# V in one sweep of 512 columns, chunks as halves of the contraction, and the key stage moved right behind Q

**Trace summary.** The page is one execution under the profiler, slowest core; times in us unless marked ns, Lnnn a source line. Parts: engine busy times, 40 slices in busy tenths (PEclk is TensorE's granted clock), DMA queues, the critical chain, the costliest instruction groups (busy, mean ns, idle before and its releaser), DMA issues.

```text
span 642.4 us, 5989 instructions; the slowest of 8 cores (627.1 to 642.4 us)
## 1 busy us (share of the span) xinstructions
PE 514.6 (80%) x2122; PEld 333.8 (52%) x2122; DVE 349.0 (54%) x812; ACT 195.7 (30%) x392; POOL 122.4 (19%) x133
## 2 busy tenths in 40 slices
PE   1998999999799998698667775777577667868795
PEld 1998898788798988543223332233222222323331
DVE  3944303467756575896655565565555564333444
ACT  3546852245553322332031021121121122110123
POOL 0000000000000051154232333234224222322300
PEclk9887999999888897799787878878989787887899
DMA  8999172046997859999999999999999999999994
GB/s 235 324 231 326 48 263 99 34 147 203 312 365 219 326 181 327 365 305 329 347 342 338 332 326 336 340 339 333 336 331 337 332 335 337 340 335 331 336 338 175
DMA packets 28398, 185.23 MB, mean 288 GB/s; under 512 B 3536, under 2 KB 3920, under 8 KB 7632
## 3 DMA queue, kind: packets, MB, share of 16 engines
q0 software_dynamic: 18576, 134.23, 61.7%
q1 hardware_dynamic: 9792, 50.61, 24.2%
HBM read 184.30 MB, written 0.52 MB: 288 GB/s over the span
## 4 chain that ended last, share of the span: by engine, by line
DMA 44%; PE 42%; DVE 8%; issue 3%; ACT 3%; SPq 0%; POOL 0%; DVEq 0%; POOLq 0%; ACTq 0%
DMA expert_rows<-experts,expert 39%; PE banks L732 14%; PE banks L182 6%; PE banks L184 6%; PE banks L183 6%; PE banks L487 5%; DMA w_raw<-weights 4%; DVE expert_rows L1206 3%; PE banks L467 2%; DVE w_lo L937 2%; PE banks L459 1%; DMA diff_tab<-diff_bias 1%; DVE x_gained L991 1%; ACT w_hi L742 1%; DVE xT L937 1%
## 5 line engine op out<-in xcount | busy, mean ns | idle before, releaser
L732 PE MATMUL banks<-expert_rows,diag 128*128 128x512 f32 x512 | 273.4, 695 | 98.2 <-ACT diag L912 98.2
L732 PEld LDWEIGHTS banks<-expert_rows,diag 128*128 128x128 f32 x512 | 111.3, 224 | 259.7 <-issue 134.0
L1206 DVE CUSTOM_DVE_ANT_0 expert_rows<-expert_rows,banks 128x1024 f32<-128x1024 f32 x128 | 155.4, 1219 | 155.4 <-DMA expert_rows<-experts,expert 155.1
L442 POOL DMA_INDIRECT expert_rows<-experts,expert x127 | 120.3, 948 | 485.5 <-PE banks L732 229.4
L182 PE MATMUL banks<-w_hi,xT 128*128 128x256 f32 x240 | 74.1, 309 | 17.9 <-DVE w_lo L937 15.7
L906 ACT ACTIVATE act<-hidden,rstd_sb 128x4 f32<-128x4 f32 (+2 forms) x39 | 11.5, 296 | 226.6 <-DVE hidden L1206 226.6
L937 DVE TENSOR_TENSOR w_lo<-w_raw,w_hi 128x2048 fp32r<-128x2048 f32 (+1 forms) x22 | 48.3, 2193 | 51.3 <-ACT w_hi L742 51.3
L183 PE MATMUL banks<-w_lo,xT 128*128 128x256 f32 x240 | 71.9, 300 | 0.0
L184 PE MATMUL banks<-w_hi,xT 128*128 128x256 f32 x240 | 71.8, 299 | 0.0
L912 ACT ACTIVATE diag<-ident_sb,act_w 128x128 f32<-128x128 f32 x128 | 41.9, 391 | 69.8 <-DVE act_w L1211 68.1
L182 PEld LDWEIGHTS banks<-w_hi,xT 128*128 128x128 f32 x240 | 50.5, 210 | 19.4 <-issue 13.8
(11 more groups left out here) (188 smaller groups left out, 447.7 us busy)
## 6 DMA issues: line engine op xcount, KB each, us to landing
w_raw<-weights SPq DMA_DIRECT2D x32, 1024.0 KB, 10.8
x_gained<-x_turned SPq DMA_DIRECT2D x8, 512.0 KB, 12.5
x_raw<-x_rows SPq DMA_DIRECT2D x8, 512.0 KB, 14.5
diff_tab<-diff_bias SPq DMA_DIRECT2D x4, 512.0 KB, 7.7
expert_rows<-experts,expert POOLq DMA_INDIRECT x127, 27.4
w_raw<-weights SPq DMA_DIRECT2D x2, 512.0 KB, 9.9
swa_tab<-swa_bias SPq DMA_DIRECT2D x1, 1024.0 KB, 17.1
gate_bias_sb<-gate_bias SPq DMA_DIRECT2D x1, 1024.0 KB, 6.4
```

Source lines behind the costliest of these rows:

```text
L442: eng.indirect_dma_start(rows[j % ROWS][:, :], None, experts, bass.IndirectOffsetOnAxis(expert[:, j:j + 1], 0)).then_inc(row_in[j % ROWS], 16)
L732: last = nc.tensor.matmul(bank[:, 2 + b, :], diag[j % DIAGS][:, :], rows[j % ROWS][:, D + b * 512:D + (b + 1) * 512], start=False, stop=j ...
L1206: nc.vector.tensor_tensor_reduce(out=u, in0=u, in1=x_ps, scale=1.0, scalar=0.0, op0=ALU.mult, op1=ALU.add, accum_out=hidden[:, j:j + 1]).t ...
```

**Old kernel.**

| what | value |
|---|---|
| time, median of 3 runs | 635.04 us (633.71 to 636.02) |
| the profiled execution: span of its slowest core | 642.4 us (the 8 cores: 627.1 to 642.4 us) |
| TensorE matmul / weight load busy | 514.6 us (80%) / 333.8 us (52%) |
| VectorE / ScalarE / GpSimd busy | 349.0 us (54%) / 195.7 us (30%) / 122.4 us (19%) |
| DMA | 185.23 MB, mean 288 GB/s |
| chain that ended last | DMA 44%, TensorE 42%, VectorE 8%, issue 3%, ScalarE 3% |
| of it: gather of expert rows | 39% |
| matmuls of V, Q, gates and window keys, 128x256 | 3 lines of 240, 309, 300 and 299 ns each |
| matmuls of the keys, 128x512 | 3 lines of 64, 400, 391 and 390 ns each |

**Task.**

```python
proj = rms_norm(x, norm_mix_g) @ w_in           # split into qa, ka, va, qb, kb, vb, gate
ya = sliding_window_sink_attention(qa, ka, va, sinks) @ w_up_a
yb = differential_attention(qb, kb, vb, lam, subln_g) @ w_up_b
x = x + (sigmoid(g)[:, 0] * ya + sigmoid(g)[:, 1] * yb) @ w_out
xn2 = rms_norm(x, norm_ffn_g)
q = (xn2 @ wq).reshape(128, 8, 2, 128)          # 8 heads, two halves
best, experts = top16_of_product_keys(q, subkeys)
act = gelu(xn2 . u[experts]) * softmax(best)    # 16 experts of each head
y = rms_norm(x + sum(act * v[experts]), norm_final_g)
```

**Patch.** V is computed in one sweep with 512 columns. Its weights come as two chunks that each hold half of the 1024 rows of all 512 columns, in place of all rows of 256 columns, and the chunks of Q, gates and output product are cut the same way. A product of 512 columns then sums over two chunks. The first four x tiles come in halves too, and the first weight chunk comes in three pieces, the first of them on the DMA queue of ScalarE. The eight sums of V take all eight banks. The key stage follows Q and the window keys directly, and the window attention runs between the key products. The bias tables of differential attention are loaded from the queue of ScalarE.

```diff
-CHUNKS = ([("V", 0), ("Q", 0), ("Q", 1), ("Q", 2), ("Q", 3), ("SW", 0), ("V", 1), ("K", 0), ("K", 1)]
+CHUNKS = ([("V", 0), ("V", 1), ("Q", 0), ("Q", 1), ("Q", 2), ("Q", 3), ("SW", 0), ("K", 0), ("K", 1)]
...
-RAW_KB = [128, 136, 144, 24, 32, 40, 48, 112, 120, 80]
-EARLY_RAW = 3
-LATE_RAW = [0, 1, 2, 3, 0, 1, 4, 5, 6, 2, 3, 0, 1, 4, 5, 6, 7, 8, 2, 3, 0, 1, 4, 9]
+RAW_KB = [128, 136, 144, 24, 32, 40, 48, 112, 120, 80, 152]
+EARLY_RAW = [0, 1, 2, 10, 0, 1, 2, 10, 0]
+LATE_RAW = [1, 2, 0, 3, 1, 2, 4, 5, 6, 0, 3, 1, 2, 4, 5, 6, 7, 8, 0, 3, 1, 2, 4, 9]
...
+HALF = KT // 2
+WIDE = 2 * WC
+NEAR = SLOTS // 2
+X_PIECES = ([(s, 0, HALF) for s in range(NEAR)] + [(s, HALF, KT) for s in range(NEAR)]
+            + [(s, 0, KT) for s in range(NEAR, SLOTS)])
+FIRST_PIECES = [(0, 1), (1, 2), (2, 4)]
...
-FRONT = [("gain", 0), ("low", 0), ("split_first", 0), ("gain", 1), ("split_first", 1), ("low", 1), ("gain", 2)]
-_between = {
-    4: [("square", 0)],
-    5: [("split", 1), ("split", 2), ("square", 1), ("rstd", 0), ("value_out", 0)]}
-for _s in range(SLOTS):
-    FRONT += [("value", 0, _s)]
-    if _s + 3 < SLOTS:
-        FRONT += [("gain", _s + 3)]
-    if _s + 2 < SLOTS:
-        FRONT += [("low", _s + 2)]
-    FRONT += _between.get(_s, [])
+FRONT = [
+    ("first_high", 0), ("gain", 0), ("first_low", 0), ("low", 0), ("first_high", 1), ("first_low", 1),
+    ("first_high", 2), ("first_low", 2), ("gain", 1), ("gain", 2), ("low", 1), ("gain", 3), ("low", 2), ("split", 1), ("low", 3)]
+for _p in range(4, len(X_PIECES)):
+    FRONT += [("gain", _p)] + [("low", _p - 1)] * (_p > 4)
+FRONT += [("low", len(X_PIECES) - 1)]
+FRONT += [("value", _s, _kh) for _kh in range(2) for _s in range(NEAR)]
+FRONT += [("value", _s, _kh) for _s in range(NEAR, SLOTS) for _kh in range(2)]
 _O = NUMBER["O", 0]
 FRONT += [
-    ("query", 0), ("split", 3), ("query", 1), ("query_out", 0), ("split", 4), ("square", 2), ("query", 2),
-    ("query_out", 1), ("split", 5), ("query_out", 2), ("turn_q", 0), ("query", 3), ("turn_q", 1), ("square", 3),
-    ("split", 6), ("swa_kv", 0), ("turn_q", 2), ("query_out", 3), ("square", 4), ("swa_kv", 1), ("square", 5),
-    ("turn_q", 3), ("swa_kv_out",), ("lambda", 0), ("square", 6), ("square", 7), ("rstd", 1),
-    ("value", 1, 0), ("turn_k",), ("value_out", 1), ("value_out", 2), ("value_out", 3), ("diagonals",), ("split", 7),
-    ("lambda", 1), ("value", 1, 1), ("value", 1, 2), ("swa_scores",), ("spread",), ("value_out", 4),
-    ("swa_softmax",), ("value", 1, 3), ("value", 1, 4), ("value_out", 5), ("value", 1, 5), ("swa_turn", 0),
-    ("value", 1, 6), ("value_out", 6), ("swa_turn", 1), ("value", 1, 7), ("swa_turn", 2), ("key", 0, 0),
-    ("value_out", 7), ("swa_turn", 3), ("split", 8), ("key_out", 0, 0), ("key_low", 0, 0), ("key", 0, 1), ("swa_values",), ("query_split",),
-    ("key", 1, 0), ("key_out", 0, 1), ("key_low", 0, 1), ("scores", 0), ("key", 1, 1), ("key_out", 1, 0),
-    ("key_low", 1, 0), ("key", 2, 0), ("key_out", 1, 1), ("key_low", 1, 1), ("softmax", 0), ("key_out", 2, 0),
-    ("key_low", 2, 0), ("scores", 1), ("turn_w", 0, 0), ("key", 3, 0), ("softmax", 1), ("turn_w", 0, 1), ("key_out", 3, 0),
-    ("key_low", 3, 0), ("split", 9), ("key", 2, 1), ("attend", 0), ("turn_w", 1, 0), ("key_out", 2, 1), ("key_low", 2, 1),
+    ("square", 0), ("square", 1), ("rstd", 0), ("square", 2), ("value_out", 0), ("square", 3), ("value_out", 1),
+    ("square", 4), ("square", 5), ("square", 6), ("square", 7), ("rstd", 1), ("value_out", 2), ("value_out", 3), ("split", 2),
+    ("diagonals",), ("value_out", 4), ("lambda", 0), ("value_out", 5), ("lambda", 1), ("split", 3), ("value_out", 6),
+    ("split", 4), ("spread",), ("query", 0), ("query", 1), ("value_out", 7), ("query", 2), ("query_out", 0), ("turn_q", 0), ("query", 3),
+    ("split", 5), ("swa_kv", 0), ("split", 6), ("query_out", 1), ("turn_q", 1), ("swa_kv", 1), ("split", 7),
+    ("key", 0, 0), ("swa_kv_out",), ("turn_k",), ("swa_scores",), ("key", 0, 1), ("key_out", 0, 0), ("key_low", 0, 0),
+    ("split", 8), ("swa_softmax",), ("key", 1, 0), ("key_out", 0, 1), ("key_low", 0, 1), ("swa_turn", 0), ("swa_turn", 1), ("key", 1, 1),
+    ("swa_turn", 2), ("key_out", 1, 0), ("swa_turn", 3), ("key_low", 1, 0), ("query_split",), ("swa_values",), ("key", 2, 0),
...
+    ("key_out", 1, 1), ("key_low", 1, 1), ("scores", 0), ("key", 3, 0), ("softmax", 0), ("key_out", 2, 0),
+    ("key_low", 2, 0), ("scores", 1), ("turn_w", 0, 0), ("key", 2, 1), ("softmax", 1), ("turn_w", 0, 1), ("key_out", 3, 0),
+    ("key_low", 3, 0), ("split", 9), ("attend", 0), ("turn_w", 1, 0), ("key_out", 2, 1), ("key_low", 2, 1),
...
+    ("low_m", 2), ("out", 0, None, 0, 4), ("turn_m", 3), ("low_m", 3), ("split_low", _O + 2), ("out", 1, None, 0, 2),
+    ("out", 1, None, 2, 4), ("split_high", _O + 3), ("residual", 0), ("residual", 1), ("out", 2, 0, 0, 4),
+    ("split_low", _O + 3), ("turn_x2", 0), ("out", 2, 1, 0, 4), ("turn_x2", 1), ("out", 3, 0, 0, 4), ("residual", 2), ("out", 3, 1, 0, 4),
...
+def wide(t, k, cols=slice(None)):
+
+    return t[:, 2 * k:2 * k + 2, :].rearrange("p i c -> p (i c)")[:, cols]
...
             load_xT(0)
-            eng.dma_start(g_mix[:, :], mix_gain).then_inc(S["gain_in"], 16)
-            half = KT // 2
-            eng.dma_start(raw[0][:, :half, :], weights[0][:, :half, :]).then_inc(S["first_in"], 16)
-            load_xT(1)
-            eng.dma_start(raw[0][:, half:, :], weights[0][:, half:, :]).then_inc(w_in[0], 16)
-            for s in range(2, SLOTS):
-                load_xT(s)
+            eng.dma_start(raw[0][:, 2:4, :], weights[0][:, 2:4, :]).then_inc(S["second_in"], 16)
+            for p in range(1, NEAR):
+                load_xT(p)
             load(1)
+            for p in range(NEAR, len(X_PIECES)):
+                load_xT(p)
             load_x(0)
             load_x(1)
+            load_x(2)
             load(2)
+            eng.dma_start(ident, ident_d).then_inc(S["ident_in"], 16)
+            for s in range(3, SLOTS):
+                eng.wait_ge(S["x_lo"], x_piece(s - 3, KT) + 1)
+                load_x(s)
             load(3)
-            eng.dma_start(ident, ident_d).then_inc(S["ident_in"], 16)
             eng.dma_start(iota[:, :], iota_d).then_inc(S["small_in"], 16)
             eng.dma_start(sink[:, :], sinks.partition_broadcast(P)).then_inc(S["small_in"], 16)
             eng.dma_start(lam_in[:, :, :], diff_lambda.partition_broadcast(P)).then_inc(S["small_in"], 16)
             eng.dma_start(g_sub[:, :], subln_g.partition_broadcast(P)).then_inc(S["small_in"], 16)
-            eng.wait_ge(S["x_lo"], SLOTS)
-            load_x(2)
             load(4)
             load(5)
-            load_x(3)
-            load_x(4)
-            load(6)
-            for s in range(5, SLOTS):
-                if s == SLOTS - 1:
-                    eng.wait_ge(S["sumsq"], 1)
-                load_x(s)
+            eng.wait_ge(S["x_lo"], len(X_PIECES))
+            eng.wait_ge(S["sumsq"], SLOTS)
             eng.dma_start(swa_tab[:, :, :], swa_bias).then_inc(S["swa_tab_in"], 16)
             eng.dma_start(diff_tab[:, :], diff_bias[0]).then_inc(S["diff_tab_in"], 16)
-            load(7)
-
+            for n in range(6, LATE + 2):
+                load(n)
             eng.wait_ge(S["swa_masked"], 1)
             eng.dma_start(bias[:, :], gate_bias.partition_broadcast(P)).then_inc(S["gate_bias_in"], 16)
-            for n in range(8, LATE + EARLY_RAW):
-                load(n)
+            load(LATE + 2)
             eng.wait_ge(S["spread"], 1)
             eng.dma_start(gain_final[:, :], gains["norm_final_g"].partition_broadcast(P)).then_inc(S["gain_final_in"], 16)
-            def load_table(h):
-                eng.wait_ge(S["masked"], h)
-                eng.dma_start(diff_tab[:, :], diff_bias[h]).then_inc(S["diff_tab_in"], 16)
-
-            load_table(1)
-            load_table(2)
-
             eng.wait_ge(S["k_sum"], NEAR_USED)
-            for n in range(LATE + EARLY_RAW, LATE + 6):
+            for n in range(LATE + 3, LATE + 6):
                 load(n)
             used_wait(eng, S, LATE - 1)
             for n in range(LATE + 6, NUMBER["U", 0]):
                 load(n)
-            load_table(3)
...
+            def half_product(to, left, n, start, stop, cols=slice(None), k0=0, k1=HALF):
+
+                u, first = split_slot(n), HALF * (CHUNKS[n][1] % 2)
                 for k in range(k0, k1):
-                    last = three_pass(nc, bank[:, c % 2, 0:WC], mT[:, 0, k, :], mT[:, 1, k, :], wh[u][:, k, :],
-                                      wl[u][:, k, :], k == 0, k == KT - 1)
+                    last = three_pass(nc, to, left[0](first + k), left[1](first + k), wide(wh[u], k, cols),
+                                      wide(wl[u], k, cols), start and k == k0, stop and k == k1 - 1)
                 return last
+
+            def x_tile(s):
+                return [lambda k, i=i: xT[:, s, i, k, :] for i in range(2)]
...
```

(150 more changed lines are left out.)

120 lines of the change are left out of this document (50 added, 70 removed).

**Estimate beforehand.** TensorE was taken to set the pace between 13 and 148 us, then a weight-fed stage and the gather. The terms -1.5 - 4 - 4.7 - 1 + 2 + 3 = -6 gave 629 us, range 619 to 638.

**After the run.** Change in run time: +4.5%.

The changed kernel takes 664.92 us (median of 5 runs, 662.09 to 673.21), against 635.65 us before: the ratio is 1.0452, with a 95% interval of 1.0429 to 1.0476. It is 29 us slower, where 629 us had been forecast. The ratio leaves out executions in which one die (cores 0 to 3 or 4 to 7) ran longer than the other at a lower granted clock, and is therefore not quite the quotient of the medians. In the profiled execution (672.54 us) every core's mean granted clock was lower (0.800 to 0.882) than that of any core before (0.885 to 0.897). I compare stages on core 0 of each kernel, which was granted 1.00 up to 70 us and, apart from restarts behind pauses, again up to 220 us, and treat the clock by itself.

The account below looks back on a forecast made before the run.

Parts of the forecast that it names:

- 3 us of new waits: Between V, Q and keys: query splits wait for V's split slots, key splits for Q's, costing 3 us.
- strongest way to a slower kernel: Split slots free only at V's end, later splits pile up, TensorE idles some 12 us, restarts cold: 642 us; slower 0.16.
- A gain of 4.7 us: In Q: closing a 2.52 us gap for a late chunk, and the slow 24 matmuls behind it, saves 4.7 us.
- A start 4 us earlier: At the start: x halves and a quarter-chunk first weight piece bring the first matmul forward by about 4 us.
- A wider product saves little: In V: 192 matmuls of 512 columns for 384 of 256, 44 us instead of 46, about 1.5 us saved.
- The table of differential attention: In the chain: a 7.17 us wait for this table may give back 1 us if issued right behind its release.
- Everything behind the keys shifts as a whole: Behind the keys: the stage fed by weight transfers and the gather shift whole with the key stage's end.
- The clock: In V's second half, moved into a crowded stretch at granted clock 0.81: about 2 us lost over its 192 matmuls.

**Why the prediction was wrong.**

The forecast was 629 us, a gain of 6, and the kernel took 664.9 us, 29 more. The main cause is that TensorE, which sets the pace up to the last key product, now stops there. On a core with its full clock it paused for 11.0 us between V and the last key product and lost 5.8 us more in slow matmuls behind the pauses; the same core of the kernel before had no pause over 0.3 us. The pauses come from the order of steps. With the splits (the making of the high and low part of a weight chunk) moved ahead of Q's evictions on ScalarE, and nothing else changed, the kernel took 651.1 us, 14 less. With the window turns spread between key products as well, it took 636.8 to 639.0 us in five of eleven runs; in the other six a pair of cores fell behind, and the median was 646.1 us. By the medians order alone gave back 19 of the 29 us.

The loss has two parts. Cores at a mean clock of 0.90 or more took 644.7 us on average in the changed kernel, against 627.3 us before, and reordering brought that to 632.3 us: 12 of 17 us. The rest of the 29 us goes with the granted clock: cores at a lower clock ended up to 16 us behind the others in the same run, and set the time. Even reordered, the kernel is not faster than before, and no run tells which of its other parts costs the rest.

Point by point:

- The step that failed: "3 us of new waits", set down for Q's splits that wait for V's split slots and key splits that wait for Q's. The waits for splits measured 6.8 us (4.81 + 1.95) and 2.4 us of slow matmuls behind them, on a core with its full clock. The long one was the split of the last Q chunk, whose slot is that of the first Q chunk and not one of V's, and it was not the slot that held it: in ScalarE's order it stood behind the eviction and the turning of Q, which wait for TensorE. It began at 68.94 us, and at 62.52 us, as soon as the slot was free, once moved ahead. ScalarE, VectorE and TensorE then work one after the other (1.9 us for the high part, 2.3 us for the low part). The Trainium skill says in "PSUM — Partial Sum Buffer", section "Engine vs sequencer instructions", that the queues of ScalarE and VectorE are strict FIFO; the trace agrees, with 6.2 us of idle ScalarE (3.74 + 2.47) ahead of that split, all but about 1 us of it after its slot had come free.
- Left out altogether: the second V sweep had been what TensorE did while the window attention went through VectorE and ScalarE. With the key stage right behind Q, the four window turns stood side by side between key products, and cost 2.9 us in pauses and 3.4 us in slow matmuls. With key products put between them these pauses were gone, and the last key product of core 0 was done 4.4 us earlier.
- Named as the strongest way to a slower kernel: splits piling up at V's end, 12 us idle and 642 us. The kind was right: splits behind evictions, and a restart at low speed. The place was not: TensorE went from V to Q without a pause and stopped behind the third Q chunk. That the pauses of a core with its full clock came to 11.0 us, near those 12, is in part luck, as only 6.8 of them were waits for splits. The slow matmuls and the clock of other cores were too small in it, and slower was given a chance of 0.16.
- A gain of 4.7 us was taken from a gap of 2.52 us in Q on the slowest core of the one profiled execution. Four of its eight cores had such a gap (2.19 to 3.22 us) and four had at most 0.53 us there, so on these there was little or nothing to win. In the changed kernel all eight cores stop for 4.81 us in Q instead.
- A start 4 us earlier: it came 1.9 us earlier on core 0, and over the eight cores 0.8 us earlier on average, from 2.2 us earlier to 1.6 us later. The 4 KB of the norm's gain, moved to ScalarE's queue, landed after 8.1 us instead of 3.1 on core 0, and VectorE waited for them. With the gain loaded first the wait passed to the x tile, and V ended 1 us earlier.
- A wider product saves little, 1.5 us: right. On core 0 the V sweep took 46.4 us with 512 columns and 48.2 us with 256, and the kernel's time was 664.9 and 665.1 us.
- The table of differential attention, 1 us to win: no gain, it still held the chain of a slow core for 7.54 us (7.17 before).
- Everything behind the keys shifts as a whole: right in the main. On core 0 of the changed kernel the last key product came 11.8 us later, the first gather 15.4 and the end 18.3, so the delay was handed on and grew. From the other side, a pause of 5.6 us put into the kernel before, with slow matmuls behind it, made it 9 us slower (633.5 to 642.6 us).
- The clock: 2 us were set down for V's second half at a clock of 0.81. On core 3 of the profiled execution V's matmuls followed each other by 0.269 instead of 0.242 us, which is 5.2 us, and the clock did not come back: it was 0.81 nearly throughout to 250 us, where before it was 1.00 from 60 to 160 us. In a run of 664.9 us the cores at a mean of 0.905 took 641 to 647 us, those at 0.83 took 661 to 663. So some 16 us of the slowest core's time in this run (663.0 against 647.3) go with the clock, and the waits make most of the rest.

What stays open is why more cores are held at 0.81 in the changed kernel. Not by the width of V (as often with 256 columns), and not by a pause alone (with one put into the kernel before, no core's mean was below 0.896). It grew rarer as the pauses went: a mean clock below 0.87 was found in 25 of 40 cases (8 cores in five executions) of the changed kernel and in 22 of 48 with V in 256 columns, which has the same pauses, in 8 of 32 with the splits early, in 7 of 88 with the turns spread as well, and in 8 of 160 of the kernel before. No run shows how the pauses and the low clock hang together. The Trainium skill describes in "TensorE: Matmul & The Clock Gate", section "Seeing it yourself", a current limit that takes a whole die to 13/16 of its clock under dense matmuls on several cores and holds it there. The level agrees (0.81), the die does not: between 30 and 60 us cores 0 and 1 had 1.00 and cores 2 and 3 of the same die 0.81.

**What to carry to other kernels.**

When work is taken out of the middle of a stage that TensorE paces, list what that work had been covering: each step of the other engines that has a product as its input and the next product as its user now needs something else to stand between. Size a wait by walking the order of each engine, not by when a buffer comes free, and put the split of the next operand ahead of evictions that wait for TensorE. Before counting a gap as a gain, look for it on several cores, and judge a repair by more than one core of one execution.

**What the runs showed of the hardware.**

- A pause of 4.8 to 5.6 us cost TensorE about 2 us more behind it. Its granted clock was 0.50 of full speed (1.2 instead of 2.4 GHz) between 73.3 and 78.4 us, behind the pause of 4.81 us. There, 512-column products follow each other by 0.44 instead of 0.24 us; behind the pause of 5.63 us put into the kernel before, 256-column products followed by 0.20 instead of 0.12.
- The level of 0.81 came by neighbouring pairs of cores: 2 and 3, and 4 and 5, within the V sweep of the changed kernel, 6 and 7 only behind the pause in Q, and 4 and 5 alone with V in 256 columns. It lasted over stretches with hardly any DMA traffic (on core 3 a mean of 0.73 between 125 and 150 us, at 6 GB/s).
- Four kilobytes can hold up a start. On core 0 they took 3.1 us to land as the second transfer of SyncE's queue, 2.6 us as its first, and 8.1 us as the second transfer of ScalarE's queue, behind 256 KB of weights.
